# A decoder layer on one core: the MLP's up product by seven block products too, with its outputs kept in DRAM and the down product run product by product

## What was changed

The up product: the first two pairs of units stay plain, with 512 columns of rows per product; the other 14 pairs are done by the seven products, each with a K of 512 (twelve matmuls of 512 columns) over sums of blocks of the input made once (S1 to S4) and sums of blocks of the weights made per pair. The sample rows become the stationary operand, with 256 moving columns of weights; the result is turned and its halves summed by a small matmul (`up_fold`). VectorE and ScalarE finish each pair; GpSimd makes the sums of its hidden blocks, and seven operands per pair (1.8 MB) go to DRAM.

The down product is seven products one after the other, each over all 16 pairs. A step takes one operand (128 x 512, 256 KB) from DRAM into a ring of four slots; ScalarE and VectorE split it and its weight block into high and low; TensorE does twelve matmuls of 512 columns into four PSUM banks, and two more for the sample rows in the first four products. A product's tiles are read from PSUM once, at its end. GpSimd forms the sums of the weight blocks meanwhile. `acc` is gone.

```diff
-FB = 4
-N_WINO = 14
+N_PAIR, N_PLAIN = 16, 2
+N_STEPS = 7 * N_PAIR
+            def hidden_out(w):
+                sp.wait_ge(f_sum, 4 * (w + 1))
+                sp.dma_start(hidden_dram[w], fo[:, 0:7, :]).then_inc(f_out, 16)
+            def operand(s):
+                p, w = divmod(s, N_PAIR)
+                if s - 4 in (5 * N_PAIR - 1, 6 * N_PAIR - 1):
+                    sp.wait_ge(b_t, 4 * ((s - 4) // N_PAIR + 1))
+                elif s >= 4:
+                    sp.wait_ge(b_pe, s - 3 - (s - 4 >= 5 * N_PAIR) - (s - 4 >= 6 * N_PAIR))
...
+                if p == 0:
+                    sp.wait_ge(f_out, 16 * (w + 1))
+                sp.dma_start(opf[s % 4][:, 1, :], hidden_dram[w][:, p, :]).then_inc(a_in[s % 4], 16)
...
+            for s in range(5, N_STEPS):
+                operand(s)
+                p, w = divmod(s, N_PAIR)
+                if p == 0 and w % 2 == 0 and w // 2 + 1 < N_PAIR // 2:
+                    down_units(0, w // 2 + 1)
+                if p == 0 and w % 2 and w < 15:
+                    down_units(1, w // 2 - 2)
+                if p == 0 and w > 12:
+                    down_units(1, w - 8)
+                if p == 1:
+                    down_units(2 + w // 8, w % 8)
...
@@ gpsimd: sums of the input, once; sums of a pair's hidden blocks
+            def s1_part(a):
...
+                chained(pool.tensor_tensor(s, xn[:, 0, k, cols].bitcast(f32), xn[:, 0, k2, cols].bitcast(f32), ALU.add))
+                chained(pool.tensor_tensor(s, s, xn[:, 1, k, cols].bitcast(f32), ALU.add))
+                pool.tensor_tensor(s, s, xn[:, 1, k2, cols].bitcast(f32), ALU.add).then_inc(s1_sum, 1)
+            def hidden_sums(w):
+                f = lambda i: fo[:, i, :]
+                pool.wait_ge(f_r, 4 * (w + 1))
+                pool.tensor_tensor(f(F_S1), f(F_A21), f(F_A22), ALU.add).then_inc(f_sum, 1)
+                pool.tensor_tensor(f(F_S3), f(F_A11), f(F_A21), ALU.subtract).then_inc(f_sum, 1)
...
@@ scalar: high parts of a step of the down product
+            def high(s):
+                p, w = divmod(s, N_PAIR)
+                i = s % 4
+                act.wait_ge(a_in[i], 16 * (s // 4 + 1))
+                act.activation(op[i][:, 0, :], opf[i][:, 1, :], ACT.Copy)
...
+                act.activation(op[i][:, 2, :], wb[RAW_OF[p]][:, w, :], ACT.Copy).then_inc(b_hi, 1)
@@ vector: their low parts; a finished tile
+            def low(s):
+                p, w = divmod(s, N_PAIR)
+                i = s % 4
+                dve.wait_ge(b_hi, s + 1)
+                dve.tensor_tensor(op[i][:, 1, :], opf[i][:, 1, :], op[i][:, 0, :].bitcast(f32), ALU.subtract)
+                dve.tensor_tensor(op[i][:, 3, :], wb[RAW_OF[p]][:, w, :], op[i][:, 2, :].bitcast(f32), ALU.subtract).then_inc(b_lo, 1)
+            def gathered(p, j, dst, other):
+                dve.wait_ge(b_t, 4 * p + j + 1)
+                dve.tensor_tensor(c_row(dst, j), c_row(other, j), ps[:, down_bank(p, j), :], ALU.add).then_inc(ev_d, 1)
@@ tensor
+            def up_sample(w):
...
+                for k in range(KD):
                     for part in range(2):
+                        mm = pe.matmul(out, xs[:, k, :, :].rearrange("p a n -> p (a n)"), both[:, :, part, k * P:(k + 1) * P],
+                                       start=k == 0 and part == 0, stop=k == KD - 1 and part == 1)
+            def product(bank, rows_, cols_, first):
+                (ah, al), (bh, bl) = rows_, cols_
+                for k in range(4):
+                    c = slice(k * P, (k + 1) * P)
+                    pe.matmul(ps[:, bank, :], bh[:, c], ah[:, k, :], start=first and k == 0, stop=False, skip_group_check=True)
+                    pe.matmul(ps[:, bank, :], bh[:, c], al[:, k, :], start=False, stop=False, skip_group_check=True)
+                    mm = pe.matmul(ps[:, bank, :], bl[:, c], ah[:, k, :], start=False, stop=k == 3, skip_group_check=True)
+                mm.then_inc(up_m, 1)
+            def up_pair(w):
+                q = w - N_PLAIN
...
+                product(1, block_of(1, 0), columns(wr, 1, 1), True)
+                pe.wait_ge(c_relu, 4 * N_PLAIN + q if q else 5)
+                product(0, block_of(0, 0), columns(wr, 1, 0), True)
+                pe.wait_ge(w_lo, U_M + 2 * w + 2)
+                up_sample(w)
+                pe.wait_ge(t_lo, 2 * q + 1)
+                pe.wait_ge(c_cp, 3 * q + 1)
+                if q == 0:
+                    pe.wait_ge(s_lo_r, 6)
+                product(0, sum_of(S2), columns(tw, 1, 0), False)
+                up_fold(w)
...
+                product(2, sum_of(S1), columns(tw, 1, 1), True)
+                pe.wait_ge(t_lo, 2 * q + 2)
+                pe.wait_ge(c_cp, 3 * q + 2)
+                if q == 0:
+                    pe.wait_ge(s_lo_r, 7)
+                product(0, block_of(0, 1), columns(tw, 0, 0), False)
+                pe.wait_ge(c_cp, 3 * q + 3)
+                product(2, sum_of(S4), columns(wr, 0, 1), False)
+                pe.wait_ge(c_add, 3 * q + 2)
+                product(0, block_of(1, 1), columns(tw, 0, 1), False)
...
+            def down_product(p, w, j):
+                x = op[(N_PAIR * p + w) % 4]
+                out = ps[:, down_bank(p, j), :]
+                rows_ = slice(j * P, (j + 1) * P)
+                pe.matmul(out, x[:, 0, rows_], x[:, 2, :], start=w == 0, stop=False)
+                pe.matmul(out, x[:, 0, rows_], x[:, 3, :], start=False, stop=False)
+                return pe.matmul(out, x[:, 1, rows_], x[:, 2, :], start=False, stop=w == N_PAIR - 1)
...
+            for s in range(N_STEPS - 4):
+                p, w = divmod(s, N_PAIR)
+                pe.wait_ge(b_lo, s + 1)
+                for j in range(4):
+                    if w == 0:
+                        down_tile_free(p, j)
+                    mm = down_product(p, w, j)
...
+                if p < 4:
+                    down_sample(p, w).then_inc(b_pe, 1)
+                elif w < N_PAIR - 1:
+                    mm.then_inc(b_pe, 1)
...
+            pe.wait_ge(b_lo, N_STEPS)
+            for j in range(4):
+                for w in range(N_PAIR - 4, N_PAIR):
+                    mm = down_product(6, w, j)
+                mm.then_inc(b_t, 1)
```

More of the change, by code:

```diff
@@ L55 @@
 G_M = G_E + RT
[L56 to L80, removed]
+RAW_OF = [0, 1, 2, 3, 2, 0, 1]
+S2, S1, S4 = range(3)
+F_A11, F_A12, F_S4, F_S1, F_S2, F_S3, F_A22, F_A21 = range(8)
 NVEC = 62
@@ L248, in build @@
[L248 to L251, removed]
+        xf = at("xf", [P, 2, KD, ROWS], XN)
+        s_op = at("s_op", [P, 3, 2, 4, 512], R24, f32r)
+        s_raw = at("s_raw", [P, 3, 2, 4, 512], R24)
+        tw = at("tw", [P, 2, 2, D], R24 + 49152, f32r)
+        twf = at("twf", [P, 2, 2, D], R24 + 49152)
+        cc = at("cc", [P, 3, 512], A3)
@@ L447, in _ @@
                 x_load(r)
-            with sp.Fori(1, (U_W + 2) // 2) as pair:
+            with sp.Fori(1, (U_M + 2) // 2) as pair:
                 for s in range(2):
@@ L451, in _ @@
                     unit(pair * 2 + s, s)
[L453 to L462, removed]
@@ L476, in _, with up_units @@
-            r = ORDER[-1]
+            def up_units(w):
+                if w > N_PLAIN:
+                    sp.wait_ge(t_sum, 4 * (w - N_PLAIN))
+                for t in range(2):
+                    n = U_M + 2 * w + t
+                    sp.wait_ge(w_lo, n - 1)
+                    unit(n, t)
+            def hidden_out(w):
[7 more added lines that the diff above has]
+                    sp.wait_ge(b_pe, s - 3 - (s - 4 >= 5 * N_PAIR) - (s - 4 >= 6 * N_PAIR))
+                elif s == 0:
+                    sp.wait_ge(t_sum, 4 * (N_PAIR - N_PLAIN))
+                    sp.wait_ge(w_lo, U_M + 2 * N_PAIR)
+                elif s == 1:
+                    sp.wait_ge(up_s, N_PAIR)
+                elif s == 2:
+                    sp.wait_ge(up_m, 7 * (N_PAIR - N_PLAIN) - 1)
+                else:
+                    sp.wait_ge(f_r, 4 * N_PAIR - 1)
+                if p == 0:
+                    sp.wait_ge(f_out, 16 * (w + 1))
+                sp.dma_start(opf[s % 4][:, 1, :], hidden_dram[w][:, p, :]).then_inc(a_in[s % 4], 16)
@@ new lines, in _ @@
+            up_units(1)
+            up_units(2)
+            for w in range(N_PAIR - 3):
+                hidden_out(w)
+                up_units(w + 3)
+            hidden_out(N_PAIR - 3)
+            hidden_out(N_PAIR - 2)
+            down_units(0, 0)
+            for s in range(4):
+                operand(s)
+            down_units(0, 1)
+            down_units(0, 2)
+            operand(4)
+            down_units(0, 3)
+            hidden_out(N_PAIR - 1)
+            for s in range(5, N_STEPS):
+                operand(s)
+                p, w = divmod(s, N_PAIR)
[7 more added lines that the diff above has]
+                    down_units(2 + w // 8, w % 8)
+                if p == 6 and w in (4, 6, 8, 10):
+                    r = (w - 4) // 2
+                    sp.wait_ge(y_r, r + 1)
```

(297 more changed lines are left out.)

782 lines of the change are left out of this document (279 added, 503 removed).

## What the kernel has to compute

```python
# x_prompt: 1024 rows, x_sample: 8 x 8 rows; D_MODEL = 1024, D_FF = 4096
def finish_layer(x, attn_o, pool_z, ga, gp, w_attn_up, w_pool_up, w_out,
                 g_post_mix, g_pre_mlp, g_post_mlp, w_mlp_up, w_mlp_down):
    a = attn_o @ w_attn_up
    p = pool_z @ w_pool_up
    m = jax.nn.sigmoid(ga) * a + jax.nn.sigmoid(gp) * p
    h = x + rms_norm(m @ w_out, g_post_mix)
    f = jnp.square(jax.nn.relu(rms_norm(h, g_pre_mlp) @ w_mlp_up)) @ w_mlp_down
    return h + rms_norm(f, g_post_mlp)
```

## Baseline

| what | before |
|---|---|
| measured time, median of 3 | 1321.23 us (1316.27 to 1321.68) |
| the profiled execution, its span | 1319.4 us |
| TensorE: matmuls busy | 1304.3 us (99%) |
| VectorE busy | 699.8 us (53%) |
| ScalarE busy | 570.7 us (43%) |
| GpSimd busy | 450.3 us (34%) |
| granted clock of TensorE, mean | 0.998 of full |
| DMA over the span | 84.42 MB, 64 GB/s |

### Profiler output for the unedited kernel

One profiled execution on the slowest core, in us unless ns is written; L12 is line 12 of the kernel. 1 busy time (PEld: TensorE's weight loads), 2 busy tenths in 40 slices (PEclk: granted clock), 3 DMA queues, 4 the chain that ended last, 5 costly groups with the idle time before them and its releaser, 6 DMA issues.

```text
span 1319.4 us, 20407 instructions
## 1 busy us (share of the span) xinstructions
PE 1304.3 (99%) x7495; PEld 1207.0 (91%) x7495; DVE 699.8 (53%) x1076; ACT 570.7 (43%) x1068; POOL 450.3 (34%) x541
## 2 busy tenths in 40 slices
PE   8999999999999999999999999999999999999998
PEld 6999989999999998889988998999899989998986
DVE  6478842222222236557566566656665666566257
ACT  6355534111111144336445544654455446445433
POOL 4002682000000001004466456645754575467010
PEclk9999999999999999999999999999999999999999
DMA  8211001110111125321110111011101110110152
GB/s 255 100 34 33 22 28 38 49 48 33 48 49 48 41 70 177 128 106 39 64 64 0 64 64 64 0 64 64 55 9 64 64 35 28 64 64 32 65 183 104
DMA packets 23638, 84.42 MB, mean 64 GB/s; under 512 B 3202, under 2 KB 3282, under 8 KB 23562
## 3 DMA queue, kind: packets, MB, share of 16 engines
q1 hardware_dynamic: 17968, 64.30, 14.1%
q0 software_dynamic: 5472, 19.12, 4.5%
q10 hardware_dynamic: 146, 0.27, 0.1%
HBM read 74.38 MB, written 10.39 MB: 64 GB/s over the span
## 4 chain that ended last, share of the span: by engine, by line
PE 94%; DVE 3%; ACT 2%; DMA 1%; issue 1%; SPq 0%; DVEq 0%; ACTq 0%
PE ps L1930 20%; PE ps L1553 19%; PE ps L1554 19%; PE ps L1555 19%; PE ps L1803 9%; PE ps L1574 2%; PE ps L1963 2%; DVE pr L1181 1%; PE ps L1811 1%; ACT pr L783 1%; DMA xrow<-in_x_prompt 1%; PE ps L1777 1%; PE ps L1720 0%; DVE pr L1219 0%; DVE pr L1214 0%
## 5 line engine op out<-in xcount | busy, mean ns | idle before, releaser
L1553 PE MATMUL ps<-xn,wr 128*128 128x384 f32 (+1 forms) x1360 | 447.6, 329 | 0.0
L1554 PE MATMUL ps<-xn,wr 128*128 128x384 f32 (+1 forms) x1360 | 445.4, 327 | 0.0
L1555 PE MATMUL ps<-xn,wr 128*128 128x384 f32 (+1 forms) x1360 | 445.3, 327 | 0.0
L1553 PEld LDWEIGHTS ps<-xn,wr 128*128 128x128 f32 x1360 | 256.4, 188 | 1.0
L1554 PEld LDWEIGHTS ps<-xn,wr 128*128 128x128 f32 x1360 | 256.4, 189 | 0.6
L1555 PEld LDWEIGHTS ps<-xn,wr 128*128 128x128 f32 x1360 | 256.2, 188 | 0.0
L633 POOL TENSOR_TENSOR acc<-acc,tmp 128x512 f32<-128x512 f32 x160 | 239.5, 1519 | 46.6 <-ACT tmp L959 44.7
L1405 DVE TENSOR_TENSOR acc<-acc,ps 128x512 f32<-128x512 f32 x216 | 143.3, 684 | 37.8 <-PE ps L1930 31.3
L959 ACT ACTIVATE tmp<-ps 128x512 f32<-128x512 f32 x168 | 97.2, 597 | 150.8 <-PE ps L1930 120.3
L1930 PE MATMUL ps<-wdh,wfh 128*128 128x512 f32 x392 | 130.3, 390 | 0.0
L1930 PE MATMUL ps<-wdl,wfh 128*128 128x512 f32 x392 | 130.1, 390 | 0.0
(11 more groups left out here) (292 smaller groups left out, 1848.6 us busy)
## 6 DMA issues: line engine op xcount, KB each, us to landing
raw<-in_weights SPq DMA_DIRECT2D x78, 512.0 KB, 3.8
wdf<-in_weights SPq DMA_DIRECT2D x28, 512.0 KB, 4.1
xrow<-in_x_prompt SPq DMA_DIRECT2D x8, 512.0 KB, 8.7
xr<-in_x_prompt POOLq DMA_DIRECT2D x8, 512.0 KB, 5.7
residual_rows<-h POOLq DMA_DIRECT2D x8, 512.0 KB, 3.0
hb<-residual_rows POOLq DMA_DIRECT2D x8, 512.0 KB, 10.8
out_y_prompt<-hb SPq DMA_DIRECT2D x7, 512.0 KB, 2.6
g<-in_vectors POOLq DMA_DIRECT2D x3, 512.0 KB, 4.8
```

The source lines that it names most:

```text
L1553: pe.matmul(out, wh, rh, start=(i == 0), stop=False)
L1554: pe.matmul(out, wh, rl, start=False, stop=False)
L1555: mm = pe.matmul(out, wl, rh, start=False, stop=(i == last))
```

## Expected

TensorE was taken to bound the MLP: about 720 us before, about 680 us after, 40 us less, with about 20 us lost again to idle stretches. Forecast 1301 us, range 1283 to 1324.

## Timing with the edit

The kernel now needs 1.3% more time.

The kernel after takes 1337.32 us (median of 4 runs, 1335.01 to 1338.37) against 1318.98 us for the kernel before (median of 4). The ratio is 1.0134, 95% interval 1.0113 to 1.0155: slower by about 18 us, where 1301 us and faster were forecast.

What follows compares the result with a forecast made beforehand.

Steps and rivals of the forecast that it cites:

- That the seven products shorten TensorE's work: Whole MLP on TensorE: about 720 us before, about 680 us after, 40 us less, all on the path while TensorE stays fed.
- That the seams cost about 20 us: MLP after the change: TensorE will not always be fed, and its idle stretches together cost about 20 us.
- the start of the seven products: First seven-product pair, up product: input sums, long operations chained over three engines, come late; some 8 us.
- the ring of four slots: Down product: 4 x 2.73 us from load to release; row finishing in products six and seven eats the slack, some 3 us.
- the last four steps: Down product's end: TensorE waits for all four operands, the last loaded only when step 107 frees its slot; near 6 us idle.
- Up to down: Start of the down product: first steps stand behind the last pair's store and the weight loads; some 3 us.
- The way in which it was to end on the other side: Down product: ring's round trip exceeds four steps, about 0.5 us more on each of 112; 1340 us; slower by over 0.5% 0.13.
- The round trip: Down product's ring, one operand slot: load, splits and matmuls take nearly 10 us of the 4 x 2.73 us available.

## Looking back

### Why the prediction was wrong

**The main cause.** TensorE's matmuls in the MLP did become shorter, but TensorE, which before had never waited in the MLP, was starved at the seams of the new schedule. Before, it was busy for 723.2 us without a gap. In the changed kernel with the input sums left out and the down product's seams filled, the same matmuls took 699.4 us: 24 us saved. The changed kernel itself adds 31.1 us of idle time, and its matmuls take 708.9 - 699.4 = 9.5 us longer, nearly all of it at half clock behind idle stretches; its tail is 2 us longer, and its MLP starts 2.5 us earlier by the two traces. 31.1 + 9.5 + 2 - 2.5 - 24 is about 16 us, near the 15.4 us between the two profiled spans (1334.8 and 1319.4 us). Of the 36 us between the forecast of 1301 us and the measured 1337 us, some 16 us are a saving that was put too large and some 20 us are losses that were put too small.

**That the seven products shorten TensorE's work: right in kind, too large.** The prediction put the new MLP at 680 us and the saving at 40 us. It was 699 us and 24 us. The old side of the sum came out 3 us short, since transposes and a sample sum were left out of it; the new side 19 us short. The same 3 us are missing in it, and the sample rows and folds took 37 us for the forecast's 33. The larger term is the price of a matmul of 512 columns: 0.227 us was read from the down product of the old loop, but a pair of the new up product takes 21.73 us for 84 of them, 1.92 us for the sample rows and 0.39 us for the fold, so 0.231 us each, and a step of the first four down products 3.22 us for 14, so 0.230 us. Over 2844 matmuls that is about 10 us. For the up product the prediction's own rows held the better price: a plain unit took 11.85 us for 24 passes over 1088 columns, 0.232 us per 512. Why the spacing differs was not tried.

**That the seams cost about 20 us: the step that failed.** The prediction named most seams (the start of the seven products, the first down steps, the ring of four slots, the last four steps) and gave them 8, 3, 3 and 6 us. They cost some 40 us, clock included.

- *The start of the seven products, put at 8 us.* Without the sums of input blocks the kernel took 1317.1 us, 20.2 us less. About half of it is GpSimd: with its six additions alone left out, the kernel took 1326.6 us, 10.7 us less. The additions take 17.8 us, and in that time VectorE's operations with two inputs in SBUF take two to three times as long (6.70 for 2.35 us, 3.42 for 1.22 us). The other half is the sums' own work on VectorE and ScalarE and their waits in order, which no run takes apart. The prediction gave the chain 8 us without a working, and nothing in it allows for VectorE, busy for 60 of the 68 us from 597 to 665 us, being held up by GpSimd's additions as well. The Trainium skill, SBUF — State Buffer, section "Who interferes with whom", says that a VectorE instruction with two SBUF inputs contends with a GpSimd one that reads SBUF, while one with at most one SBUF input outside the two-port modes doesn't. The trace agrees: 1.22 us became 3.42 us for two SBUF inputs, and it was 0.67 us beside GpSimd and 0.68 us without where one input came from PSUM.
- *The reload of the residual rows, not in the sum at all.* GpSimd's queue loads 2.1 MB and later 2.4 MB at once; an operand issued beside them landed after 6.56 and 9.19 us, with 2.7 us the median, while the DMA engines were busy for 94% of the time or more, and TensorE stood for 0.9 and 3.5 us. With the loads spread over the steps, both waits went.
- *Up to down, put at 3 us, and the last four steps, put at 6 us.* They measured 5.0 us and 5.3 us of standing still, and the half clock behind each cost some 2 us more. In the first, GpSimd's sums of the last hidden blocks held VectorE again: its two low parts took 1.55 and 1.75 us there, where 0.69 us is the time alone. The reason given for the last four steps was right: the last operand can be loaded only when a slot is free. With these two and the reload mended, all work kept, the kernel took 1322.8 us, 14.5 us less.

**That an idle stretch costs its own length: a missing term.** Behind four waits of 5 to 6 us, and behind one of 2.0 us, the records show the granted clock at half, 1.2 GHz, with matmuls 0.43 us apart in place of 0.23 us for some 3.5 us each time. In all that made about 9 us, of which the prediction had nothing. In the old profile the clock is full all through the MLP; its one stretch of matmuls at half clock, ahead of it (190.8 to 194.2 us, matmuls of 320 columns 0.27 us apart, elsewhere 0.15), stands behind small attention matmuls and not behind a wait, so it shows what the half clock costs and not that an idle stretch brings it.

**The way in which it was to end on the other side** was a ring of four slots too shallow, at half a microsecond on each of 112 steps. By the prediction's own terms that would end near 1354 us (1321 less 40, with 56 for the ring and 17 for the other losses) and not at the 1340 us that it gives, and that the measured time lies near 1340 us is chance. The ring wasn't it: most steps run at 3.22 or 2.75 us, 0.04 and 0.02 us over the forecast. The round trip was put at nearly 10 us, but its own figures (a load of 3 us, four operations of 0.6 us, 2.73 us of matmuls) add up to 8.1 us. A few steps, about ten, ran at about 3.4 us, as slow as VectorE's two subtractions beside GpSimd's sums of weight blocks (1.70 us each); that is some 2 us in all. With the seams filled and the sums out, 1301.2 us was reached through the same ring.

### What to carry to other kernels

When an engine has no idle time before a change, the saved work is only half of the forecast: list every place where the new schedule hands over (the first use of a sum, the change of phase, the last steps that need all buffers at once, a reload in bulk) and price each by the full chain of engines, each operation at the duration that it has beside the others. GpSimd's additions are not free because GpSimd is idle: beside them VectorE's operations on two SBUF tensors took two to three times as long here. A bulk load with time to spare should be spread over the steps when a small load in the same stretch feeds the bounding engine: spreading 4.5 MB, with two changes of order, brought 14.5 us here.

### What the runs showed of the hardware that was not expected

- VectorE's subtraction of 128 x 1024 elements took 3.35 us on average beside GpSimd's additions of 128 x 1024 (2.4 to 3.4 us each) and 1.18 us alone; an operation with one input in PSUM kept its 0.67 us.
- The granted clock fell to half behind waits of 5.0, 5.1, 5.3 and 6.0 us, but also behind one of 2.0 us (it ended at 602.7 us, with matmuls 0.43 us apart from 604.2 us on), and not behind one of 3.5 us (it ended at 1247.5 us). At the same place in the down product, with the input sums left out, it fell behind a wait of 4.05 us. What sets these apart is open.
- A load of 256 KB took 2.7 us from issue to landing as the median, and 6.56 and 9.19 us beside 2.1 and 2.4 MB loaded from another engine's queue. The mean over 20 us hides it: the DMA engines were busy for 51% and 44% of the two stretches of 20 us around the longer one, but for 94% of the 9.19 us themselves.
